# Moving the decay rows, the norm columns and C's work within the first groups of a hybrid encoder layer

**Trace summary.** How to read it: one execution, slowest core, us unless ns; L and a number is a source line. 1 busy time by engine, 2 the same in 40 slices (tenths; PEclk the granted TensorE clock), 3 DMA queues, 4 the chain that set the end, 5 groups by cost and what they waited for, 6 DMA issues and landing times.

```text
span 984.0 us, 17149 instructions; the slowest of 8 cores (977.7 to 984.0 us)
## 1 busy us (share of the span) xinstructions
PE 948.3 (96%) x6995; PEld 850.9 (86%) x6995; DVE 613.1 (62%) x857; ACT 478.4 (49%) x752; POOL 85.0 (9%) x97
## 2 busy tenths in 40 slices
PE   8999999999999999987999999999999899999997
PEld 6999999999999999976979999999998566655674
DVE  5554334443434435777868888885644677798995
ACT  5232223222221223574666667763212766778875
POOL 0110011100110011301100111111200000000000
PEclk9999999999999999998999999999999899999999
DMA  7332332243223212639353234332433996799994
GB/s 236 94 100 86 115 100 71 65 123 99 85 65 102 104 53 61 180 108 302 111 170 95 88 109 118 110 121 74 89 81 97 329 299 187 208 325 319 333 328 164
DMA packets 40982, 145.25 MB, mean 148 GB/s; under 512 B 5156, under 2 KB 5428, under 8 KB 40648
## 3 DMA queue, kind: packets, MB, share of 16 engines
q1 hardware_dynamic: 39332, 140.26, 46.3%
q0 software_dynamic: 1328, 3.64, 1.5%
q10 hardware_dynamic: 244, 0.26, 0.1%
HBM read 141.96 MB, written 2.17 MB: 146 GB/s over the span
## 4 chain that ended last, share of the span: by engine, by line
PE 73%; DVE 11%; ACT 5%; issue 5%; DMA 5%; SPq 0%; DVEq 0%; ACTq 0%
PE ps L1446 54%; PE ps L1474 12%; DVE cvt L1298 3%; DVE wl L1197 3%; PE ps L1425 2%; ACT wh L894 2%; DMA raw<-w 2%; DMA rawx<-w 2%; PE ps L1632 1%; DMA h<-x 1%; DVE xp L1147 1%; PE ps L1656 1%; PE ps L1587 1%; ACT cvt L977 1%; DVE xdd L1309 0%
## 5 line engine op out<-in xcount | busy, mean ns | idle before, releaser
L1446 PE MATMUL ps<-xh,wh 128*128 128x264 f32 (+1 forms) x1360 | 281.4, 288 | 4.2 <-DVE xl L1203 2.2
L1446 PE MATMUL ps<-xl,wh 128*128 128x264 f32 (+1 forms) x1360 | 277.7, 285 | 0.0
L1446 PE MATMUL ps<-xh,wl 128*128 128x264 f32 (+1 forms) x1360 | 277.5, 285 | 0.0
L1197 DVE TENSOR_TENSOR wl<-raw,wh 128x1024 fp32r<-128x1024 f32 (+2 forms) x183 | 223.4, 1230 | 80.2 <-ACT wh L894 78.5
L894 ACT ACTIVATE wh<-raw 128x1024 fp32r<-128x1024 f32 (+2 forms) x183 | 182.0, 1005 | 137.0 <-PE ps L1446 118.7
L1446 PEld LDWEIGHTS ps<-xh,wh 128*128 128x128 f32 (+1 forms) x1360 | 211.6, 188 | 7.1 <-issue 2.0
L1446 PEld LDWEIGHTS ps<-xl,wh 128*128 128x128 f32 (+1 forms) x1360 | 211.0, 188 | 0.0
L1446 PEld LDWEIGHTS ps<-xh,wl 128*128 128x128 f32 (+1 forms) x1360 | 210.5, 188 | 0.0
L1197 DVE TENSOR_TENSOR wl<-rawx,wh 128x1024 fp32r<-128x1024 f32 x80 | 96.2, 1222 | 17.8 <-ACT wh L894 16.5
L894 ACT ACTIVATE wh<-rawx 128x1024 fp32r<-128x1024 f32 x80 | 83.2, 1055 | 19.9 <-DMA rawx<-w 13.7
L1298 DVE SCALAR_TENSOR_TENSOR cvt<-xp,par_s,cvt 128x528 f32<-128x528 f32 (+1 forms) x96 | 69.3, 722 | 13.7 <-ACT cvt L977 11.4
(11 more groups left out here) (263 smaller groups left out, 1247.6 us busy)
## 6 DMA issues: line engine op xcount, KB each, us to landing
raw<-w SPq DMA_DIRECT2D x151, 512.0 KB, 4.4
rawx<-w SPq DMA_DIRECT2D x80, 512.0 KB, 9.4
raw<-w SPq DMA_DIRECT2D x24, 384.0 KB, 3.1
vt<-vadd SPq DMA_DIRECT2D x1, 2560.0 KB, 21.9
kT<-kadd SPq DMA_DIRECT2D x1, 2368.0 KB, 13.1
h<-x SPq DMA_DIRECT2D x4, 528.0 KB, 11.1
raw<-w SPq DMA_DIRECT2D x8, 256.0 KB, 2.6
sini_s<-sini POOLq DMA_DIRECT2D x8, 128.0 KB, 2.4
```

The source lines that it names most:

```text
L1197: dve.tensor_tensor(wl[:, t % SLOTS, 0:n], src, wh[:, t % SLOTS, 0:n].bitcast(F32), ALU.subtract).then_inc(rest_dve, 1)
L1446: ins = pe.matmul(bank(pair(i) + a, HALF, mrows), w[:, s, k * P:k * P + mrows], x[:, k, a * HALF:(a + 1) * HALF], start=k == 0 and w is wh ...
```

**Starting point.**

- measured, median of 3: 985.55 us (984.18 to 988.35)
- the profiled execution: 985.79 us
- its span, slowest core: 984.0 us (cores 977.7 to 984.0)
- PE busy: 948.3 us, 96%
- DVE (VectorE) busy: 613.1 us, 62%
- ACT (ScalarE) busy: 478.4 us, 49%
- POOL (GpSimd) busy: 85.0 us, 9%
- mean granted TensorE clock of the slowest core: 0.989

**Computes.**

```python
def causal_conv(xbc, hist, w, b):
    L = xbc.shape[1]
    xp = jnp.concatenate([hist.astype(xbc.dtype), xbc], axis=1)
    out = b + w[0] * xp[:, 0:L]
    for j in range(1, CONV_W):
        out = out + w[j] * xp[:, j:j + L]
    return jax.nn.silu(out), xp[:, -(CONV_W - 1):]
...
    xbc, conv_state = causal_conv(xbc, conv_hist, lw['conv_w'], lw['conv_b'])
    xs, bm, cm = jnp.split(xbc, [D_SSM, D_SSM + SSM_GROUPS * D_STATE], axis=-1)
...
    dt = jax.nn.softplus(dt_raw.astype(f32) + lw['dt_bias'].astype(f32))
    a = -jnp.exp(lw['a_log'].astype(f32))
...
# ssd_chunked
    adt = (a * dt).reshape(b, nc, CHUNK, SSM_GROUPS, SSM_HPG)
    a_cs = jnp.cumsum(jnp.moveaxis(adt, 2, -1), axis=-1)
    cb = jnp.einsum('bclgn,bcsgn->bcgls', cc, bc)
    y_diag = jnp.einsum('bcgls,bcgrls,bcsgrp->bclgrp', cb, ldec, xd)
    decay_st = jnp.exp(a_cs[..., -1:] - a_cs)
    st = jnp.einsum('bcsgn,bcgrs,bcsgrp->bcgrpn', bc, decay_st, xd)
```

**Modification.** Only the order of steps changes; each engine does the same work. `cols` (the norm columns) moves from ahead of B's evacuation to behind C's first tile, and B's seed and taps to the same place; `rows0` goes one tile later. Turning C for group 0 and its convolution move from behind C's unit to behind the first x unit. `rows3` moves from behind the second x unit's taps to ahead of them. `rows4` and `rows5` move from ahead of group 1's first x unit to behind it. C's second half moves from group 2 (ahead of z) to the end of group 1 (ahead of group 2's B).

```diff
-C1_GROUP = 2
+C1_GROUP = 1
...
         add("x", (g, 0))
+        add("z", g, width=GW)
+        add("x", (g, 1))
         if g == C1_GROUP:
             add("C", 1, width=WIDE)
-        add("z", g, width=GW)
-        add("x", (g, 1))
...
     for g in range(GROUPS):
         unit("B", g)
         if g == 0:
-            before_evac("B", 0, [("rs", 1), ("evac", AT["dtf", 0]), ("cols",)])
-            steps.extend(conv_steps("B", 0))
-            unit("C", 0, [("Cturn", 0)] + conv_steps("C", 0) + [("rows1",)], {0: [("rows0",)]})
+            before_evac("B", 0, [("rs", 1), ("evac", AT["dtf", 0])])
+            unit("C", 0, [("rows1",)], {0: [("cols",)] + conv_steps("B", 0), 1: [("rows0",)]})
         else:
-            steps.extend(conv_steps("B", g, some(g - 2, ("S", g - 2))) + [("Cturn", g)] + some(g - 2, ("Sown", g - 2)) + conv_steps("C", g)
-                         + [("rows4",), ("rows5",)] * (g == 1))
-        unit("x", (g, 0), conv_steps("x", (g, 0), some(g - 1, ("T", g - 1, 0), ("T", g - 1, 1))) + some(g - 2, ("Y", g - 2)) + some(g - 3, ("YT", g - 3)))
+            steps.extend(conv_steps("B", g, some(g - 2, ("S", g - 2))) + [("Cturn", g)] + some(g - 2, ("Sown", g - 2)) + conv_steps("C", g))
+        unit("x", (g, 0), ([("Cturn", 0)] + conv_steps("C", 0) if g == 0 else []) + [("rows4",), ("rows5",)] * (g == 1)
+             + conv_steps("x", (g, 0), some(g - 1, ("T", g - 1, 0), ("T", g - 1, 1))) + some(g - 2, ("Y", g - 2)) + some(g - 3, ("YT", g - 3)))
+        unit("z", g, some(g - 1, ("T", g - 1, 2), ("T", g - 1, 3)) + some(g - 2, ("Yr", g - 2)) + [("rows2",)] * (g == 0))
+        made = conv_steps("x", (g, 1), [("rows3",)] * (g == 0))
+        unit("x", (g, 1), made[:2] + some(g - 1, ("T", g - 1, 4), ("L", g - 1)) + made[2:] + some(g - 1, ("Lm", g - 1)) + some(g - 2, ("Yn", g - 2)))
         if g == C1_GROUP:
             unit("C", 1)
-        unit("z", g, some(g - 1, ("T", g - 1, 2), ("T", g - 1, 3)) + some(g - 2, ("Yr", g - 2)) + [("rows2",)] * (g == 0))
-        made = conv_steps("x", (g, 1))
-        unit("x", (g, 1), made[:2] + some(g - 1, ("T", g - 1, 4), ("L", g - 1)) + made[2:] + some(g - 1, ("Lm", g - 1)) + some(g - 2, ("Yn", g - 2))
-             + [("rows3",)] * (g == 0))
```

**Outcome.** New time over old: 1.0070, so slower.

The changed kernel takes 992.62 us, the median of 5 runs (lowest 991.83), beside 984.88 us for the kernel before. The ratio is 1.0070, 95% interval 1.0049 to 1.0091. (The median is of all five runs; one of them, 1019.48 us, was in the slower state of the chip, and the ratio compares the means of the other runs.) The predicted time was 984.0 us with a range up to 987.5 us, a small gain; the time rose by about 8 us instead.

The account below looks back on a forecast made before the run. TensorE was taken to bound the kernel (96% busy), paced by the other engines where the change acts. Gains of 0.5 us (turns) and 1.0 us (C's second half) summed to 1.5 us, giving 984.0 us, range 978.5 to 987.5.

Parts of the forecast that it names:

- C's second half at the end of group 1: gain about 1 us: End of group 1: C's second half still waits about 2.5 us for its fourth split; gain about 1 us.
- The step on the stack wait: First groups: the 6.7 us decay-stack wait only moves, some 8 us idle before group 0's turns; 0.5 us gained.
- the clock loss repeated: Around group 0's turns: the slower clock after the long wait was expected again, as before the change.
- The start of the stretch: First groups: C runs without waiting for the columns, x's first split waits; 1.3 us gained at x's start, 1.0 by its taps.
- The alternative named as the strongest: First groups: x unit and early C half really fill idle time, 6.7 + 1.7 + 1.0 us vanish, 976 us; faster 0.27.

**Why the prediction was wrong.**

**The main cause of the result, which the prediction did not have: two large loads moved with a name.** C's second half was moved ahead of group 2's B. SP's loop issues the cached keys and values (4.9 MB) "ahead of group 2's B", so they went four tiles back too, from 442 to 465 us of the trace. B's tile was queued behind them, took 17.8 us to arrive, and TensorE waited 5.0 us for it on the slowest core, then ran B's 48 products in 8.3 us instead of 5.9. With only the place of these loads put back, the changed kernel took 985.9 us instead of 992.6, a ratio of 1.0008 (0.9998 to 1.0018) to the kernel before. With C's second half moved alone the kernel before took 993.5 us (1.0080); with the loads moved back as well, 985.7 us. The Trainium skill, "DMA: Bandwidth & Descriptors", section "Queues, rings and completion order", says that each transfer engine consumes the descriptors of a ring in order; the trace agrees, with one weight tile 17.8 us under way behind 4.9 MB, where the median one lands in 4.1 us.

**The failing step was "C's second half at the end of group 1: gain about 1 us".** C's second half was to run ahead of group 2's B, with one short wait as its only cost. The step looked at VectorE's order of splits alone and was right there: a wait of about 2.5 us for the fourth split was forecast and 2.7 us measured. It did not ask which loads hang on the position of the units. Before, the tile behind the loads took 22.7 us to arrive and still landed 10 us ahead of its products. With four extra tiles in front of the loads, the tile behind them was wanted before it had landed. Issued just as late in the kernel before, where C's tiles and not B's follow, the loads cost 2.0 us (987.3 against 985.3 us).

**The step on the stack wait was right about where the wait would go and wrong in its sum.** The prediction said that the wait for the decay rows only moves, to about 8 us ahead of group 0's turns, which would begin 0.5 us earlier, "the clock loss repeated", for a gain of 0.5 us. The wait was 8.8 us. The turns began 48.9 to 50.4 us after the second norm's reciprocal on the eight cores, where they had begun at 50.0 to 51.2, so 0.9 us earlier in the mean. But the clock loss was booked as unchanged, and it was not. Before, the slow x unit (7.6 us instead of 5.9 on the slowest core) lay ahead of the turns, so their start already contained it. After, the slow clock fell on the turns and on z behind them: with C's second half left in its old place, the slowest core took 0.85 and 1.87 us more there, 2.7 us in all, none of it hidden. In the changed kernel itself z ended 1.4 us later than before, in the mean of the cores, although the turns had begun earlier. Without C's move the change took 987.7 us against 985.3; with the turn of the decay rows put back as well it took 984.3. So moving this turn cost 3.4 us: the slow clock on the turns and z, and a start of the turns that was 1.0 us later (50.4 against 49.4 us on the slow cores). It did not gain 0.5.

**The start of the stretch** came as said, but for one cost. C's second wait for a split vanished, x's first split took its place (2.2 us), and x began 1.4 us sooner (10.7 instead of 12.1 us after the reciprocal), where 1.3 us was forecast. The prediction had no clock loss behind that new wait. On four of the eight cores of the traced execution x's 48 products then took 7.6 us, at a granted clock of 0.92 from 418 to 440 us; on the other four they took 6.1 us at 1.00. On the first four the turns of group 0 began 1.5 us later than on the others, about the whole gain of the early start. With C's second half and the turn of the decay rows as before, the rest of the change took 984.3 against 985.1 us, 0.9993 (0.9983 to 1.0002), not to be told from nothing.

**The runs put side by side:** from the kernel before (985.3 us), all but C's move costs 2.4 us (987.7); C's move with the loads left in place takes 1.8 us off (985.9); the loads add 6.7 us (992.6). These three steps make 7.3 us by construction; the 7.7 us of the first measurement differ from it only because the kernel before had a median of 984.9 us there. The 1.8 us were not seen when C was moved in the kernel before (ratio 1.0002, 0.9993 to 1.0012). What the early C half is worth by itself stays open between 0 and 2 us.

**The range** ended at 987.5 us, since only costs on the compute engines' order had been weighed. The alternative named as the strongest was a gain to 976 us; the way in which the time did move, a late transfer, was not among them.

**What to carry to other kernels.**

When units are moved in a schedule, list what other engines tie to their positions, the load queue above all: a condition such as "ahead of this unit's first tile" moves megabytes with it. For each big load ask when the next tile in the same queue is wanted. And when a wait is moved, look at what runs right after it: here the slow clock fell on that work (7.6 us instead of 5.9 for a unit, 4.7 instead of 2.8 for z), and which work it is decides whether the loss is hidden.

**What was not expected of the hardware.**

- The same two loads took between 17.9 and 21.8 us (vt, issue to landing) on the eight cores of one execution, and the slowest core decides. By neighbouring numbers the spans were 988.0 and 977.6, 989.5 and 982.7, 981.4 and 989.3, 990.1 and 984.8 us: in each pair one core fast, one slow. In the four executions of the changed kernel of 992.7 us or less this holds for all 16 pairs: one core lies above the median of the eight and one below. The Trainium skill, "HBM Reference", section "Specifications (TRN2)", says that the two cores of a memory domain share its bandwidth; the spans fit that, but no run here shows that it is the reason.
- The clock loss behind a short wait is not a fixed price. Behind a wait of 2.2 us in the changed kernel, the same 48 products took 7.6 us on four cores and 6.1 us on four. In one execution of the kernel with C's second half and the turn of the decay rows in their old places, the 30 products behind a wait of 2.4 us took 4.41 us on core 1 and 5.91 us on core 2.
